# Neighbourhood attention as a software pipeline over head pairs, and two output projections in two passes

## The chip, the cores and the metric

One core of a Trainium2 chip. The time is the device time of one launch in microseconds (us): 3602.86 us is the median of three runs of the kernel before, 3601.08 the lowest and 3602.98 the highest. The profile is of one further execution.

## The reference

Two transformer blocks in float32 on 512 latent tokens ("lat") and 256 context tokens ("ctx") of width 1024. The change touches the two mixers of the first block:

```python
h_lat = rms_norm(x_lat, norm1_g[i]) * (1 + sc1) + sh1
...
out_lat, out_ctx = na_mixer(h_lat, h_ctx, w_qkv, w_o, ...)   # layer 0
out_lat, out_ctx = hgrn2_mixer(h_lat, h_ctx, w_in, ..., w_o, ...)  # layer 1
x_lat = x_lat + g1 * out_lat
x_ctx = x_ctx + cg1 * out_ctx                                # layer 0 only
x_lat = x_lat + g2 * swiglu(rms_norm(x_lat, norm2_g[i]) * (1 + sc2) + sh2, ...)
```

`na_mixer` is attention of 16 heads of 64: each latent query sees a window of 8 x 16 latent positions with a relative bias, and all 256 context keys; queries and keys are normalised per head, the softmax runs over both kinds of keys, and `o @ w_o` is the output. `hgrn2_mixer` is a gated scan in both directions of 8 heads of 128, with its own `@ w_o`. The modulation (sc1, g1 and so on) is a product of a vector with `ada_w`.

## The kernel before

All activations lie transposed (128 channels x tokens), in 8 chunks of 128 channels. A float32 product is made of reduced ones: each operand is split into a high and a low half, and TensorE does high x high, low x high and high x low. The unit of work is a **piece**: 128 output channels, whose 128 x 1024 weights come by one DMA into one of three `w_raw` buffers; ACT casts them to `w_high` (L1185), VectorE subtracts for `w_low` (L1514), and TensorE runs 8 chunks of three 128 x 512 products (L914 to L916), with context also three of 128 x 256 (L919 to L921), into PSUM banks 0 to 3. The piece's **epilogue** evicts the bank: for q, k and v it copies on ACT and VectorE, for an output projection ("res") VectorE adds into the residual X (L1588 lat, L1590 ctx), ACT squares it (L1166 `square`) and GpSimd adds the squares up (L1951, six adds), and a last product on TensorE ("ssum", L939 to L948) gives the sum for the next norm.

A Python class `Schedule` writes one list of events before anything runs. Every engine walks this list in order and emits its own part of each event; semaphores join the engines. So the order of the list is the order of each engine's queue. `piece` writes the chunks; after chunk 1 it writes the epilogue of the piece before, and `fill_ada` one step of the modulation (a weight load and two 128 x 1024 products on VectorE, L1526); after every chunk from the second on, `tick` advances the **mixer**, a generator, by some steps. `interleave` starts the mixer of one head beside the pieces of the next.

In the attention a head pair has three pieces (q, k, v), so 21 ticks, and a mixer of 32 steps (L217 to L239): `na_in` (16 DMAs per head for the bias panels); three `na_vt` (v turned on TensorE); twice `na_sum` and `na_nrm` (sum of squares of q or k on TensorE, logarithm and exponential on ACT, L1166 `rstd`, product on VectorE, L1661); nine empty steps (`NORM_STEPS`); and five query tiles, each a `na_sc`, `na_tu` and `na_va`:
- `na_sc`: scores on TensorE (L982) into two banks; per head VectorE adds the bias (L1673) and takes the maximum (L1678), ACT exponentiates with a sum (L1166 `na_p`), VectorE takes the reciprocal and scales (L1683, L1687).
- `na_tu`: turning of the probabilities (L992), copied out by ACT (L1353).
- `na_va`: product with the turned v (L1009), copied out by VectorE (L1695).

The score of a tile stands two tiles ahead of its product in the list. The mixer's results go into banks 4 to 7 in rotation; a use waits until the use four before it is read out (`mix_uses`: `na_sum` by the logarithm, `na_sc` by the exponential, `na_tu` by the copy, `na_va` by VectorE's copy).

After the eighth head pair's pieces its mixer runs with nothing beside it. Then `to_h` splits the attention's output into halves for 8 chunks (ACT L1220 to L1228, VectorE L1573, L1575), and 8 pieces `na_o` follow, then the sums and the norm. The scan stage has the same form: 8 heads of 5 pieces, a mixer of 34 steps, of which the last head's second half runs alone, `to_h`, 8 pieces `hg_o` without context, sums, norm.

```python
while self.bg_done * self.bg_slots < self.bg_steps * self.bg_used:   # tick: steps per chunk
    self.bg_done += 1
    next(self.bg, None)
```

## Time and profile before

| | |
|---|---|
| median of three runs | 3602.86 us |
| profiled execution, its own time | 3599.17 us |
| its span | 3597.40 us |
| TensorE busy | 3328.5 us, 93% |
| VectorE, ACT, GpSimd busy | 1747.3, 1273.6, 399.4 us |
| chain that ended last | TensorE 80%, VectorE 7%, ACT 5%, GpSimd 4% |
| granted clock, mean | 0.974 |

The profile calls TensorE PE (PEld for its weight loads), VectorE DVE, ScalarE ACT, GpSimd POOL and SyncE, which issues the weight loads, SP. PEclk 1.00 is 2.4 GHz. The attention's output projection begins at 522.40 us and the scan's at 1658.69.

### The profile page before, as it was taken

How to read it: one execution, taken by the hardware profiler on the slowest of the kernel's cores; microseconds unless marked ns; L12 is line 12 of the kernel's file. 1: busy time of each engine (PE TensorE's matmuls, PEld its weight loads, DVE VectorE, ACT ScalarE, POOL GpSimd, SP SyncE). 2: the span in 40 equal slices, each digit the busy share in tenths (PEclk: the TensorE clock that was granted, in tenths of full speed). 3: DMA queues.
4: the chain of work that ended last, by engine and by line, in shares of the span. 5: the costliest groups of instructions: out<-in, count | busy, mean ns of one | idle time of the engine just before them, and what ended most of it. 6: DMA issues, size and time to landing. Idle time of an engine off the chain costs nothing.

```text
span 3597.4 us, 42857 instructions
## 1 busy us (share of the span) xinstructions
PE 3328.5 (93%) x17064; PEld 2756.1 (77%) x17064; DVE 1747.3 (49%) x2602; ACT 1273.6 (35%) x1965; POOL 399.4 (11%) x400
## 2 busy tenths in 40 slices
PE   3888878999999999997999999999989999999898
PEld 3777757888887778776788878887768788877686
DVE  3666667755533676765533334343333333433333
ACT  2444443212123465554322233333332333333322
POOL 1011001000001253533000000001100000011000
PEclk7999999999999999998999999999999999999999
DMA  5322213665621211111333322222223222222132
GB/s 175 86 68 64 68 47 112 193 195 191 194 91 47 64 48 48 48 42 43 101 94 95 93 96 70 76 74 79 69 67 100 91 81 72 69 83 76 53 97 85
DMA packets 107974, 318.75 MB, mean 89 GB/s; under 512 B 28160, under 2 KB 29568, under 8 KB 107264
## 3 DMA queue, kind: packets, MB, share of 16 engines
q1 hardware_dynamic: 107776, 316.00, 28.3%
q8 instruction: 137, 2.24, 0.3%
q14 instruction: 61, 0.50, 0.0%
HBM read 313.86 MB, written 2.10 MB: 88 GB/s over the span
## 4 chain that ended last, share of the span: by engine, by line
PE 80%; DVE 7%; ACT 5%; POOL 4%; issue 3%; DMA 1%; SPq 0%; DVEq 0%; ACTq 0%
PE bank L914 20%; PE bank L916 20%; PE bank L915 20%; PE bank L919 3%; PE bank L921 3%; PE bank L920 3%; PE bank L1108 1%; DVE tmp L1560 1%; PE bank L1127 1%; PE bank L1137 1%; POOL hg_d L1994 1%; ACT L1165 1%; PE bank L1009 1%; POOL hg_d L1995 1%; PE bank L982 1%
## 5 line engine op out<-in xcount | busy, mean ns | idle before, releaser
L914 PE MATMUL bank<-h_high_lat,w_high 128*128 128x512 f32 x2752 | 1136.0, 413 | 84.5 <-DVE h_low_ctx L1566 34.6
L1514 DVE TENSOR_TENSOR w_low<-w_raw,w_high 128x1024 fp32r<-128x1024 f32 (+2 forms) x440 | 537.3, 1222 | 1125.2 <-ACT w_high L1185 1123.8
L916 PE MATMUL bank<-h_high_lat,w_low 128*128 128x512 f32 x2752 | 1082.6, 393 | 0.0
L915 PE MATMUL bank<-h_low_lat,w_high 128*128 128x512 f32 x2752 | 1082.5, 393 | 0.0
L1185 ACT CAST w_high<-w_raw 128x1024 fp32r<-128x1024 f32 (+2 forms) x440 | 451.1, 1027 | 1335.0 <-PE bank L916 858.8
L914 PEld LDWEIGHTS bank<-h_high_lat,w_high 128*128 128x128 f32 x2752 | 523.0, 190 | 195.7 <-issue 63.6
L916 PEld LDWEIGHTS bank<-h_high_lat,w_low 128*128 128x128 f32 x2752 | 522.4, 190 | 113.1
L915 PEld LDWEIGHTS bank<-h_low_lat,w_high 128*128 128x128 f32 x2752 | 524.6, 191 | 79.3 <-issue 8.2
L1526 DVE SCALAR_TENSOR_TENSOR ada_product<-w_raw,c_rows 128x1024 f32<-128x1024 f32 x192 | 246.0, 1281 | 65.5 <-DMA w_raw<-in_ada_w_dram 53.8
L1951 POOL TENSOR_TENSOR rstd<-rstd,square 128x512 f32<-128x512 f32 (+1 forms) x42 | 64.8, 1544 | 1496.9 <-ACT square L1166 1496.6
L919 PE MATMUL bank<-h_high_ctx,w_high 128*128 128x256 f32 x800 | 225.6, 282 | 0.0
L920 PE MATMUL bank<-h_low_ctx,w_high 128*128 128x256 f32 x800 | 225.5, 282 | 0.0
L921 PE MATMUL bank<-h_high_ctx,w_low 128*128 128x256 f32 x800 | 225.3, 282 | 0.0
L919 PEld LDWEIGHTS bank<-h_high_ctx,w_high 128*128 128x128 f32 x800 | 151.2, 189 | 33.1
L920 PEld LDWEIGHTS bank<-h_low_ctx,w_high 128*128 128x128 f32 x800 | 151.2, 189 | 32.9
L921 PEld LDWEIGHTS bank<-h_high_ctx,w_low 128*128 128x128 f32 x800 | 153.8, 192 | 0.0
L916 PE MATMUL bank<-u_high_lat,w_low 128*128 128x512 f32 x352 | 139.0, 395 | 0.0
L915 PE MATMUL bank<-u_low_lat,w_high 128*128 128x512 f32 x352 | 138.9, 395 | 0.0
L914 PE MATMUL bank<-u_high_lat,w_high 128*128 128x512 f32 x352 | 138.3, 393 | 0.4 <-DVE u_low_lat L1610 0.4
L2006 POOL TENSOR_TENSOR ret_rot<-head_in,cos 128x512 f32<-128x512 f32 x16 | 23.4, 1461 | 974.7 <-DVE ya_low L1886 689.1
L1166 ACT ACTIVATE na_p<-bank,na_stat 128x512 f32<-128x512 f32 (+1 forms) x96 | 58.9, 616 | 150.0 <-DVE na_stat L1678 131.1
L1165 ACT ACT_TABLE_LOAD x64 | 82.1, 1283 | 71.1 <-DVE att_stat L1864 48.8
(244 smaller groups left out, 4285.4 us busy)
## 6 DMA issues: line engine op xcount, KB each, us to landing
w_raw<-in_w_in_dram SPq DMA_DIRECT2D x176, 512.0 KB, 3.5
w_raw<-in_ada_w_dram SPq DMA_DIRECT2D x88, 512.0 KB, 3.9
w_raw<-in_ffn_in_dram SPq DMA_DIRECT2D x88, 512.0 KB, 3.6
w_raw<-in_w_ada_dram SPq DMA_DIRECT2D x48, 512.0 KB, 4.5
w_raw<-in_hg_in_dram SPq DMA_DIRECT2D x40, 512.0 KB, 3.5
w_raw<-in_ffn_out_dram SPq DMA_DIRECT2D x32, 512.0 KB, 3.6
w_raw<-in_qkv_dram SPq DMA_DIRECT2D x24, 512.0 KB, 3.6
w_raw<-in_proj_ret_dram SPq DMA_DIRECT2D x16, 512.0 KB, 3.5
```

The source lines that it names most:

```text
L914: e.matmul(lat_b, a, h[:, k, :], start=start, stop=False)
L915: e.matmul(lat_b, a, l[:, k, :], start=False, stop=False)
L916: done = e.matmul(lat_b, b, h[:, k, :], start=False, stop=stop)
L919: e.matmul(ctx_b, a, h[:, k, :], start=start, stop=False)
L920: e.matmul(ctx_b, a, l[:, k, :], start=False, stop=False)
L921: done = e.matmul(ctx_b, b, h[:, k, :], start=False, stop=stop)
L1165: e.preload_act_table_set(name)
L1166: return e.activation(out, in_, func, **kw)
L1185: e.copy(w_hi[n % 2][:, 0:p.kn * P], raw[slot][:, 0:p.kn * P]).then_inc(s_hi, 1)
L1514: e.tensor_tensor(w_lo[n % 2][:, 0:w], raw[slot][:, 0:w], w_hi[n % 2][:, 0:w].bitcast(F32), ALU.subtract).then_inc(s_lo, 1)
L1526: e.scalar_tensor_tensor(ada_x[:, :], raw[slot][:, :], 1.0, cb[:, c, :], ALU.mult, ALU.mult, accum_out=mod[layer][:, idx, k, c:c + 1]).the ...
L1951: e.tensor_tensor(RS[:, 0:w], RS[:, 0:w], sqr[(k - 1) % 2][:, 0:w], ALU.add).then_inc(s_gadd, 1)
```

## The change

The attention's mixer starts after the piece k of its own head pair (`after=1`) and becomes a pipeline of 21 steps: sums and normalisation at steps 2 to 8, the turned v at 9 to 12, tile 0 from step 10, a new tile every 4 steps; tiles 3 and 4 of a pair run in steps 1 to 10 of the next pair. The empty steps go. The score stage is cut in two: `na_sc` (product, bias, maximum) and `na_nm` one step later (reciprocal and scaling on VectorE), with the product of the tile before in the same step. VectorE's part of the normalisation of q and k becomes `na_mul`, one or two steps after `na_nrm`; the bias panels' DMAs become `na_panel` at step 2.

Both output projections run in two passes. `project` writes 8 pieces with 7 of the 8 chunks beside the last head's mixer (33 steps, and 34 of 48 ticks in the scan); the halves of the first six (seven in the scan) chunks are made at its start, of chunk 6 of the attention at the mixer's step 11. `project_last` loads chunk 8 of all outputs as one piece: per output three (or six) products into the rotating banks, a second add into X, then square and sum.

```diff
@@ -200,6 +199,35 @@
+    def project(self, which):
+        W, layer = (self.io["na_o"], 0) if which == 0 else (self.io["hg_o"], 1)
+        def first(m):
+            if m == 0:
+                self.preload()
+                self.flush()
+                for k in range(KC - 2 if which == 0 else KC - 1):
+                    self.ev("to_h", which, k)
+            self.piece(W[m, :, 0:(KC - 1) * P], KC - 1, "hc" if which == 0 else "h", ("res", m, layer, 2, None),
+                       gate=("to_h", which) if m == 0 else None)
+        return [lambda m=m: first(m) for m in range(KC)]
+    def project_last(self, which, s):
+        W = self.io["na_o"] if which == 0 else self.io["hg_o"]
+        self.preload()
+        self.flush()
+        self.ev("to_h", which, KC - 1)
+        n = len(self.pieces)
+        self.pieces.append(Piece(W[:, :, (KC - 1) * P:KC * P].rearrange("m p c -> p m c"), KC, "hc" if which == 0 else "h", ("last", which), None))
+        self.preload()
+        for m in range(KC):
+            self.ev("last", which, m, n)
+            self.feed(s, m)
+        self.preload()
     def feed(self, s, k):
         self.ev("sq", s, k)
         if k == KC - 1:
@@ -214,29 +242,44 @@
+    def na_tile(self, i, t, step):
+        if 0 <= i and 0 <= t < 5:
+            self.ev(step, i, t)
     def na_mixer(self, i):
-        self.ev("na_in", i)
-        yield
-        for g in range(3):
-            self.ev("na_vt", i, g)
+        last = i == KC - 1
+        for t in range(21 if not last else 33):
+            if t == 0:
+                self.ev("na_in", i)
+            elif t == 2:
+                self.ev("na_panel", i)
+                self.ev("na_sum", i, 0)
+            elif t in (3, 6):
+                self.ev("na_nrm", i, t // 6)
+            elif t == 4:
+                self.ev("na_mul", i, 0)
+                self.ev("na_sum", i, 1)
+            elif t == 8:
+                self.ev("na_mul", i, 1)
+            elif t in (9, 11, 12):
+                self.ev("na_vt", i, (9, 11, 12).index(t))
+            for j, at in ((i - 1, t + 21), (i, t)):
+                if j < 0 or at < 10:
+                    continue
+                turn, phase = divmod(at - 10, 4)
+                if phase == 0 and turn < 5:
+                    self.ev("na_sc", j, turn)
+                if phase == 1 and turn < 5:
+                    self.ev("na_nm", j, turn)
+                if phase == 1 and 1 <= turn < 6:
+                    self.ev("na_va", j, turn - 1)
+                if phase == 2 and turn < 5:
+                    self.ev("na_tu", j, turn)
+            if last and t == 11:
+                self.ev("to_h", 0, KC - 2)
             yield
-        for j in range(2):
-            self.ev("na_sum", i, j)
-            yield
-            self.ev("na_nrm", i, j)
-            yield
-        for _ in range(NORM_STEPS):
-            yield
-        for s in range(5 + 2):
-            if s < 5:
-                self.ev("na_sc", i, s)
-                yield
-            if s >= 2:
-                self.ev("na_va", i, s - 2)
-                yield
-            if 1 <= s <= 5:
-                self.ev("na_tu", i, s - 1)
-                yield
     def hg_mixer(self, i):
         self.ev("hg_gate", i)
@@ -392,14 +435,9 @@
         self.first_shift()
         self.preload(2)
         self.norm(0, 0, 0)
-        self.interleave([self.na_pieces(i) for i in range(KC)], [(self.na_mixer(i), 32) for i in range(KC)], 3 * (KC - 1))
-        self.preload(2)
-        for k in range(KC):
-            self.ev("to_h", 0, k)
-        for m in range(KC):
-            self.piece(io["na_o"][m], KC, "hc", ("res", m, 0, 2, 1), gate=("to_h", 0) if m == 0 else None)
-        self.flush()
-        self.preload(2)
+        self.interleave([self.na_pieces(i) for i in range(KC)], [(self.na_mixer(i), 21 if i < KC - 1 else 33) for i in range(KC)], 21,
+                        tail=self.project(0), tail_chunks=33, after=1)
+        self.project_last(0, 1)
         self.norm(1, 0, 3)
         self.ada_rate = 2
         self.ffn(0, 1, 2)
@@ -407,14 +445,8 @@
         self.norm(2, 1, 0)
         self.ev("hg_init")
         self.interleave([self.hg_pieces(i) for i in range(HG_HEADS)], [(self.hg_mixer(i), 34) for i in range(HG_HEADS)], 5 * (KC - 1),
-                        tail_chunks=4 * (KC - 1), after=2)
-        self.preload(2)
-        for k in range(KC):
-            self.ev("to_h", 1, k)
-        for m in range(KC):
-            self.piece(io["hg_o"][m], KC, "h", ("res", m, 1, 2, 3), gate=("to_h", 1) if m == 0 else None)
-        self.flush()
-        self.preload(2)
+                        tail=self.project(1), tail_chunks=2 * (KC - 1) + 34, after=2)
+        self.project_last(1, 3)
         self.norm(3, 1, 3)
         angles = self.angles()
         next(angles)
...
@@ -656,7 +694,15 @@
                 n_low += KC
                 n_part += KC * (2 if HAS_CTX[ev[1]] else 1)
-        RES_OF = {1: (0, 2), 2: (0, 5), 3: (1, 2), 4: (1, 5), 5: (2, 2), 6: (3, 2)}
+        RES_OF = {2: (0, 5), 4: (1, 5), 5: (2, 2), 6: (3, 2)}
+        def res_done(s, k):
+            if s == 1:
+                return s_lc, k + 1
+            if s == 3:
+                return s_ll, KC + k + 1
+            return (ctx_free if HAS_CTX[s] else lat_free)[by_epi[("res", k, *RES_OF[s], s)]]
         s_nmask, s_panel = sem("s_na_mask"), [sem("s_panel0"), sem("s_panel1")]
...
@@ -696,6 +742,8 @@
             v = nth[ev]
             if kind == "shm":
                 return []
+            if kind == "last":
+                return [(s_ll, v), (s_lc, v)] if ev[1] == 0 else [(s_ll, v)]
             if kind == "shift":
                 return [(s_mod, mod_nth[(0, 0)])] if ev[1] == 0 else []
             if kind == "ssum":
@@ -838,7 +889,7 @@
                     slot, use = raw_use[ev]
                     free_raw(ev)
                     e.dma_start(raw[slot][:, :], io["shift_w"][g, quarter]).then_inc(s_raw[slot], 16)
-                elif kind == "na_in":
+                elif kind == "na_panel":
                     i = ev[1]
                     for hh in range(2):
                         if i > 0:
@@ -922,6 +973,24 @@
                     if stop:
                         done.then_inc(s_mm, 1)
+                elif kind == "last":
+                    _, which, m, n = ev
+                    a, b = w_hi[n % 2][:, m * P:(m + 1) * P], w_lo[n % 2][:, m * P:(m + 1) * P]
+                    if m == 0:
+                        e.wait_ge(s_lo, n + 1)
+                        e.wait_ge(s_tl, 2 * KC if which == 0 else 3 * KC)
+                    h, l = HhL[:, KC - 1, :], HlL[:, KC - 1, :]
+                    out = bank(ev, 0)[:, :]
+                    e.matmul(out, a, h, start=True, stop=False)
+                    e.matmul(out, a, l, start=False, stop=False)
+                    done = e.matmul(out, b, h, start=False, stop=True)
+                    if which == 0:
+                        h, l = HhC[:, KC - 1, :], HlC[:, KC - 1, :]
+                        out = bank(ev, 1)[:, 0:CTX]
+                        e.matmul(out, a, h, start=True, stop=False)
+                        e.matmul(out, a, l, start=False, stop=False)
+                        done = e.matmul(out, b, h, start=False, stop=True)
+                    done.then_inc(s_last if m < KC - 1 else s_mm, 1)
                 elif kind == "shift":
                     _, n, g, quarter = ev
                     slot, use = raw_use[ev]
@@ -1219,6 +1287,8 @@
                             act(h[:, k, :], tmp[k % 2][:, lo:lo + w], ACT.Identity, bias=mod[layer][:, idx, k, col:col + 1]).then_inc(s_nh, 1)
                 elif kind == "to_h":
                     _, which, k = ev
+                    if k == 0:
+                        e.wait_ge(s_mm, to_h_from[which])
                     if which == 0:
                         e.wait_ge(s_no, 5 * (k + 1))
                         e.copy(HhL[:, k, :], OL[:, k, :]).then_inc(s_th, 1)
@@ -1577,6 +1647,18 @@
                         e.wait_ge(s_th, 2 * KC + k + 1)
                         e.tensor_tensor(HlL[:, k, :], YL[:, k, :], HhL[:, k, :].bitcast(F32), ALU.subtract).then_inc(s_tl, 1)
+                elif kind == "last":
+                    _, which, m, n = ev
+                    layer = which
+                    e.wait_ge(s_mod, mod_nth[(layer, 2)])
+                    e.wait_ge(*((s_last, (KC - 1) * which + m + 1) if m < KC - 1 else (s_mm, n + 1)))
+                    e.wait_ge(*lat_free[by_epi[("res", m, layer, 2, None)]])
+                    e.scalar_tensor_tensor(XL[:, m, :], mix_bank[(ev, 0)][:, :], mod[layer][:, 2, m, 0:1], XL[:, m, :],
+                                           ALU.mult, ALU.add).then_inc(s_ll, 1)
+                    if which == 0:
+                        e.wait_ge(*ctx_free[by_epi[("res", m, layer, 2, None)]])
+                        e.scalar_tensor_tensor(XC[:, m, :], mix_bank[(ev, 1)][:, 0:CTX], mod[layer][:, 2, m, 1:2], XC[:, m, :],
+                                               ALU.mult, ALU.add).then_inc(s_lc, 1)
                 elif kind == "epi":
                     n, p = ev[1], pieces[ev[1]]
                     lat_b, ctx_b = banks[n % 2][:, :], banks[2 + n % 2][:, 0:CTX]
@@ -1676,6 +1758,10 @@
                         else:
                             e.wait_ge(s_nsc, job + 1)
                         e.tensor_reduce(ss[:, 0:n], b[:, :].rearrange("p (a c) -> p a c", a=n), AX_X, ALU.max, negate=True).then_inc(s_nmax, 1)
+                elif kind == "na_nm":
+                    _, i, ti = ev
+                    n = 1 if ti < 4 else 2
+                    w = 512 // n
                     for hh in range(2):
                         job = 2 * (nth[ev] - 1) + hh
                         pp, ss = na_p[job % 3], na_stat[job % 4]
```

Three places of the order. First ACT, in the steady attention, from a tile's copies to the normalisation's logarithms (`rstd`), of the kernel before:

```order
L1353 COPY na_pt<-bank 128x512 x2
L1166 ACTIVATE na_p,na_stat<-bank,na_stat 128x256 x4
L1353 COPY na_pt<-bank 128x512 x4
L1185 CAST w_high<-w_raw 128x1024
L1251 COPY na_v<-bank 128x256 x4
L1166 ACTIVATE square<-na_q 128x768
L1166 ACTIVATE square<-na_k 128x768
L1166 ACTIVATE rstd<-bank,vectors 128x512
```

and of the change:

```order
L1235 ACTIVATE rstd<-rstd 128x256
L1423 COPY na_pt<-bank 128x512 x2
L1235 ACTIVATE na_p,na_stat<-bank,na_stat 128x256 x4
L1235 ACTIVATE rstd<-bank,vectors 128x512
L1235 ACTIVATE rstd<-rstd 128x512
L1235 ACTIVATE rstd<-bank,vectors 128x256
L1235 ACTIVATE rstd<-rstd 128x256
L1254 CAST w_high<-w_raw 128x1024
L1321 COPY na_v<-bank 128x256 x4
```

Before, 4 copies, a cast and a piece's epilogue stood between the last exponentials of one pair and the next logarithm; now tile 4's four exponentials of one pair stand directly ahead of the logarithm and exponential of the next pair's k.

Second VectorE, at the piece's start in the steady attention, before:

```order
L1661 SCALAR_TENSOR_TENSOR na_q<-na_q,small,rstd 128x768
L1661 SCALAR_TENSOR_TENSOR na_k<-na_k,vectors,rstd 128x768
L1514 TENSOR_TENSOR w_low<-w_raw,w_high 128x1024
L1599 COPY na_q<-bank 128x256
L1526 SCALAR_TENSOR_TENSOR ada_product,mod<-w_raw,c_rows 128x1024 x2
L1673 TENSOR_TENSOR bank<-bank,na_bias 128x256
L1678 TENSOR_REDUCE na_stat<-bank 128x1
L1673 TENSOR_TENSOR bank<-bank,na_bias 128x256
L1678 TENSOR_REDUCE na_stat<-bank 128x1
```

and now:

```order
L1773 TENSOR_SCALAR na_p<-na_p,na_stat 128x512
L1735 COPY na_vt<-bank 128x256
L1584 TENSOR_TENSOR w_low<-w_raw,w_high 128x1024
L1681 COPY na_q<-bank 128x256
L1596 SCALAR_TENSOR_TENSOR ada_product,mod<-w_raw,c_rows 128x1024 x2
L1755 TENSOR_TENSOR bank<-bank,na_bias 128x256
L1760 TENSOR_REDUCE na_stat<-bank 128x1
L1755 TENSOR_TENSOR bank<-bank,na_bias 128x256
L1760 TENSOR_REDUCE na_stat<-bank 128x1
L1769 RECIPROCAL na_stat<-na_stat 128x1
```

The score's add and maximum stand behind w_low, a copy and the ada products in both; before, this was the first tile of a pair, now it is the second, and the scaling of the tile before stands ahead.

Third VectorE at the end of the attention's output projection, before (L1588 and L1590 are the adds into X, L1560 the norm):

```order
L1526 SCALAR_TENSOR_TENSOR ada_product,mod<-w_raw,c_rows 128x1024 x2
L1588 SCALAR_TENSOR_TENSOR x_lat<-bank,mod,x_lat 128x512
L1590 SCALAR_TENSOR_TENSOR x_ctx<-bank,mod,x_ctx 128x256
L1526 SCALAR_TENSOR_TENSOR ada_product,mod<-w_raw,c_rows 128x1024 x2
L1535 TENSOR_TENSOR mod<-mod,vectors 128x16
L1588 SCALAR_TENSOR_TENSOR x_lat<-bank,mod,x_lat 128x512
L1590 SCALAR_TENSOR_TENSOR x_ctx<-bank,mod,x_ctx 128x256
L1514 TENSOR_TENSOR w_low<-w_raw,w_high 128x1024 x2
```

and now (L1670 and L1672 are the first pass's adds, L1656 and L1660 those of the second, L1643 the halves of chunk 8):

```order
L1596 SCALAR_TENSOR_TENSOR ada_product,mod<-w_raw,c_rows 128x1024 x2
L1605 TENSOR_TENSOR mod<-mod,vectors 128x16
L1670 SCALAR_TENSOR_TENSOR x_lat<-bank,mod,x_lat 128x512
L1672 SCALAR_TENSOR_TENSOR x_ctx<-bank,mod,x_ctx 128x256
L1643 TENSOR_TENSOR h_low_lat<-o_lat,h_high_lat 128x512
L1645 TENSOR_TENSOR h_low_ctx<-o_ctx,h_high_ctx 128x256
L1584 TENSOR_TENSOR w_low<-w_raw,w_high 128x1024
L1656 SCALAR_TENSOR_TENSOR x_lat<-bank,mod,x_lat 128x512
L1660 SCALAR_TENSOR_TENSOR x_ctx<-bank,mod,x_ctx 128x256
L1656 SCALAR_TENSOR_TENSOR x_lat<-bank,mod,x_lat 128x512
```

The adds of eight outputs came one per piece, and now stand a second time, one after the other, behind the last chunk's halves.

## Rows read from the trace of the kernel before

**Rows 1.** Windows: stretch, length, busy us of each engine (instructions), PEclk, DMA share, GB/s.
```profile
239.10:290.70 51.60, 45.48 (x324) 37.38 (x323) 33.01 (x68) 24.57 (x53) 5.84 (x8) 1.00 0.25 70
477.70:522.40 44.70, 25.09 (x180) 17.93 (x179) 25.61 (x57) 24.12 (x56) 4.35 (x6) 0.84 0.03 6
522.40:590.00 67.60, 67.60 (x385) 59.82 (x386) 50.19 (x67) 16.34 (x29) 11.06 (x6) 0.98 0.38 121
...
1615.20:1658.70 43.50, 21.74 (x125) 19.15 (x124) 32.97 (x47) 23.79 (x38) 23.23 (x30) 0.76 0.02 4
1658.70:1703.90 45.20, 45.20 (x193) 37.28 (x194) 16.14 (x20) 11.69 (x15) 7.72 (x6) 0.96 0.25 78
```
**Rows 2.** TensorE's waits in one period: engine, line, releaser, total us, times, longest.
```profile
PE bank L992 <- ACT na_p L1166: 1.6, 1, 1.6
PE bank L992 <- DVE na_p L1687: 1.3, 2, 1.0
```
**Rows 3.** Timeline of TensorE, same period: start, us, line, operation, [idle before].
```profile
239.10 2.00 PE L982 MATMUL bank<-na_k,na_q 64*128 64x256 f32 x16
...
251.59 1.04 PE L992 MATMUL bank<-matrices,na_p 128*128 128x128 f32 x8
...
283.37 0.39 PE L914 MATMUL bank<-h_high_lat,w_high 128*128 128x512 f32 x1
...
284.40 0.39 PE L914 MATMUL bank<-h_high_lat,w_high 128*128 128x512 f32 x1
```
**Rows 4.** Timeline of VectorE, same period.
```profile
240.34 0.43 DVE L1673 TENSOR_TENSOR bank<-bank,na_bias 128x256 f32<-128x256 f32 x1 [2.27 <-PE bank L982]
...
243.66 0.49 DVE L1687 TENSOR_SCALAR na_p<-na_p,na_stat 128x512 f32<-128x512 f32 x1
...
253.98 1.22 DVE L1514 TENSOR_TENSOR w_low<-w_raw,w_high 128x1024 fp32r<-128x1024 f32 x1
...
255.46 1.21 DVE L1526 SCALAR_TENSOR_TENSOR ada_product<-w_raw,c_rows 128x1024 f32<-128x1024 f32 x1
...
257.86 0.43 DVE L1673 TENSOR_TENSOR bank<-bank,na_bias 128x256 f32<-128x256 f32 x1
```
**Rows 5.** Timeline of ACT, same period.
```profile
264.02 0.48 ACT L1166 ACTIVATE na_p<-bank,na_stat 128x256 f32<-128x256 f32 x1 [2.10 <-DVE na_stat L1678]
...
279.19 0.69 ACT L1166 ACTIVATE rstd<-bank,vectors 128x512 f32<-128x512 f32 x1 [4.25 <-PE bank L965]
```
**Rows 6.** Timeline of TensorE in both tails.
```profile
488.46 3.78 PE L982 MATMUL bank<-na_k,na_q 64*128 64x256 f32 x16 [5.41 <-DVE na_k L1661]
...
522.40 0.77 PE L914 MATMUL bank<-h_high_lat,w_high 128*128 128x512 f32 x1 [3.81 <-DVE h_low_ctx L1575]
...
592.43 1.56 PE L947 MATMUL bank<-square,matrices 128*128 128x512 f32 x4 [0.99 <-ACT square L1166]
...
1658.69 0.77 PE L914 MATMUL bank<-h_high_lat,w_high 128*128 128x512 f32 x1 [7.82 <-DVE h_low_lat L1578]
...
1705.60 1.12 PE L947 MATMUL bank<-square,matrices 128*128 128x512 f32 x2 [0.71 <-ACT square L1166]
```
**Rows 7.** Timeline of VectorE, attention's output projection.
```profile
521.24 0.69 DVE L1573 TENSOR_TENSOR h_low_lat<-o_lat,h_high_lat 128x512 fp32r<-128x512 f32 x1
...
575.88 0.74 DVE L1588 SCALAR_TENSOR_TENSOR x_lat<-bank,mod,x_lat 128x512 f32<-128x512 f32 x1
576.54 0.48 DVE L1590 SCALAR_TENSOR_TENSOR x_ctx<-bank,mod,x_ctx 128x256 f32<-128x256 f32 x1
...
578.19 2.87 DVE L1526 SCALAR_TENSOR_TENSOR ada_product<-w_raw,c_rows 128x1024 f32<-128x1024 f32 x1
```
**Rows 8.** Timeline of GpSimd, adds of squares in both projections.
```profile
578.13 1.84 POOL L1951 TENSOR_TENSOR rstd<-rstd,square 128x768 f32<-128x768 f32 x1 [6.42 <-ACT square L1166]
...
1700.25 1.29 POOL L1951 TENSOR_TENSOR rstd<-rstd,square 128x512 f32<-128x512 f32 x1 [2.00 <-ACT square L1166]
```
**Rows 9.** Timeline of VectorE, last head of the scan.
```profile
1618.26 1.10 DVE L1760 TENSOR_TENSOR hg_qb<-hg_qb,hg_q 128x512 f32<-128x512 f32 x1
```

More of the change, by code:

```diff
@@ L38 @@
 LEVELS = [64, 32, 16, 8, 4, 2, 1]
-NORM_STEPS = 9
 LAG = 3
@@ L69, in __init__ @@
         self.src, self.kn, self.rhs, self.epi, self.gate = src, kn, rhs, epi, gate
-        self.ctx = rhs in ("hc", "uc")
+        self.ctx = rhs in ("hc", "uc") and epi[0] != "last"
 class Schedule:
@@ L586, in build @@
         s_th, s_tl = sem("s_o_high"), sem("s_o_low")
+        s_last, s_ll, s_lc = sem("s_last_bank"), sem("s_last_lat"), sem("s_last_ctx")
         s_uh, s_ul = sem("s_u_high"), sem("s_u_low")
@@ L617, in build @@
         by_epi = {p.epi: n for n, p in enumerate(pieces)}
+        for n, p in enumerate(pieces):
+            if p.epi[0] == "last":
+                lat_free[n] = lat_free[n - 2]
+        to_h_from = {p.gate[1]: n for n, p in enumerate(pieces) if p.gate is not None and p.gate[0] == "to_h"}
         raw_use, raw_before, lines = {}, {}, []
@@ L825, in _ @@
                     free_raw(ev)
-                    e.dma_start(raw[slot][:, 0:p.kn * P], p.src).then_inc(s_raw[slot], 16)
+                    dst = raw[slot][:, 0:p.kn * P]
+                    if p.epi[0] == "last":
+                        dst = dst.rearrange("p (m c) -> p m c", c=P)
+                    e.dma_start(dst, p.src).then_inc(s_raw[slot], 16)
                 elif kind == "ada":
@@ L1191, in _ @@
                     else:
-                        n = by_epi[("res", k, *RES_OF[s], s)]
-                        e.wait_ge(*(ctx_free if HAS_CTX[s] else lat_free)[n])
+                        e.wait_ge(*res_done(s, k))
                     if k >= 3:
@@ L1654, in _ @@
                                   mix_bank[(ev, 0)][:, 0:n * P].rearrange("p (a c) -> p a c", c=P)).then_inc(s_nvtc, 1)
-                elif kind == "na_nrm":
+                elif kind == "na_mul":
                     _, i, j = ev
```

## The prediction

> **What bounds the kernel now.** The page first: TensorE is busy for 93% of the span and holds 80% of the chain that ended last, so time is won only where TensorE waits or runs at its lower clock. The change touches two stages, so the next view is the table by windows [rows 1]. One period of the attention over a head pair takes 51.60 us, of which TensorE is busy for 45.48: 6.1 us per pair are waits. Then come the two places where attention or scan has no projection left beside it: 44.70 us with TensorE busy for 25.09 at a mean granted clock of 0.84, and 43.50 us with 21.74 busy at 0.76. The output projection behind the first (67.60 us) has no idle time, the scan's takes 45.20 without any [rows 1]. The waits of one period [rows 2] are small ones on ACT and VectorE, each because the score, exponential, transpose and product of one tile follow each other closely. The timelines give prices [rows 3 to 9].
>
> Time to be won: 6.1 x 7 in the attention, about 20 us of idle TensorE in each lonely tail. What it costs is read from the order listings: more steps on VectorE and ACT between a score and its transpose.
>
> **One head pair.** A chunk with context takes 1.03 us (283.37 to 284.40), so 24 chunks take 24.8; with the mixer's own matmuls and the breaks TensorE needs 44.2 at full speed, and the 51.6 leave 7.4 for waits and refills. The change cuts the mixer's 14 breaks in the chunks into 17; a break loses about 0.2, so TensorE needs 44.84. The waits I take by walking the new order with the durations of the rows:
> - Tile 0: the maxima of its second half stand behind a copy of the turned v. A tile's chain on VectorE and ACT, from the first add (240.34) to the last scaled p (243.66 + 0.49), takes 3.8 [rows 4] and a little for the first score's signal, 4.04 in all; between score and transpose the new order gives TensorE two chunks and a product, 3.4 of work [rows 3]. Wait: 1.0 with the copy.
> - Tile 1: VectorE reaches the add behind w_low, a copy and the two ada products, 253.98 to 257.86, 3.9 long [rows 4], and is 1.8 late for a score that is issued in the middle of these. 1.8 + 4.04 - 3.4, less the part in which the first half's transposes run (0.4): 2.0.
> - Tile 2: the same chain with nothing ahead of it: 0.24.
> - Tile 3: ada products again, VectorE 2.4 late; here the wait shows at the product of tile 2, whose bank is freed by tile 3's exponentials: 2.5.
> - Tile 4: the product of tile 3 takes a bank that the next pair's k sum frees with its first logarithm. On ACT that row (279.19, 0.69) now stands behind tile 4's four exponentials, 0.48 each [rows 5], 1.9 together, and the first of these behind VectorE's maxima: 2.4.
>
> Together 8.1 against 7.4. Steps at nothing: the split of the score stage itself (the same rows on VectorE), the panel load as an event of its own two steps later (SP waits there for the previous pair's bias adds; three raw buffers of weights stand loaded ahead, and if that cover is gone a load of some 3.5 us shows). A period becomes 44.84 + 8.1 = 52.95, **+1.3; seven pairs, +9**.
>
> **The attention's tail.** From 477.70 to the end of the first statistics (592.43 + 1.56) are 116.3 now [rows 1, 6]. What goes: the 44.7 of the last pair alone, and 8 of 64 chunks (67.6 becomes 56 x 1.034 = 57.9). What comes: the last pair's own matmuls beside the first pass, 23.3 (at full clock, against the 25.09 that were part slow). Waits in the first pass, walked in the same way, 19 in all: at its start ACT and VectorE make the high and low halves of six chunks, 0.93 each on VectorE [rows 7], 3.2 before the first matmul and 1.4 at the last pair's first score; 3.65 at the seventh chunk, whose two halves come late behind other work; and in the last pair's tiles 2.4, 5.3, 0.2 and 2.6, since the new normalisation stands in VectorE's queue behind w_low, the eviction of the piece before (0.66 + 0.39, by 575.88, 576.54 and 576.93) and ada.
>
> Then the second pass, which can hide behind nothing: 2.3 for the last eviction, the halves of chunk 7 and the signals; 1.15 w_low; 1.03 for the first output's matmuls; two evictions at 1.05; one square 1.03; then six adds on GpSimd at 1.84 [rows 8], because before, the adds ran beside the projection one per 8.3 us and now the squares come every 1.05; and the 1.56 of the sum: 20.2, against 4.1 from the last matmul to the same point today. GpSimd's row of adds, 11 us, is what is late next. All in all 23.3 + 57.9 + 19 + 20.2 = 120.4: **+4**.
>
> At one place the trace and a rule go apart. The ada product takes 1.22 (255.46) but 2.87 beside an add of GpSimd (578.19 beside 578.13) [rows 4, 7, 8], while the eviction at 575.88 ran without such an add. The sum takes the evictions as not lengthened. The Trainium skill (SBUF — State Buffer, Who interferes with whom) says that a VectorE instruction with two inputs from SBUF contends with a GpSimd instruction that reads SBUF, and one with at most one such input doesn't; the eviction reads one input from PSUM, so by it the sum stands. The upper bound is an eviction that waits for an add each time, as the ada row does: six evictions at 1.65 more would hide all but about 4 us behind the adds. That end is in the range.
>
> **The scan's tail.** From 1615.20 to the end of its statistics (1705.60 + 1.12) are 91.5 now [rows 1, 6]. After: 0.9 earlier, since one product step moves away from the start; 7.5 of wait at the first output chunk: its low half stands on VectorE behind the last head's gates, whose last row ends at 1619.4 [rows 9], with a w_low of 1.1 and a copy of 0.4 now ahead of that, so it is ready at 1620.9 + 0.7 and a signal, while TensorE is there at 1614.3. First pass 38.2 (45.2 less 1.6 of lower clock, for 64 chunks, times 56); the last head's own matmuls 15.7 (counted at full speed; 21.74 x 0.76 = 16.5 is the bound above); waits 2.8 and that 1.6 again; then the second pass with six adds of 1.29 [rows 8]: 1.65 + 1.15 + 0.6 + 2 x 0.66 + 0.65 + 7.7 + 1.1 = 14.3, say 14.5. Sum 79.4: -12. VectorE is filled to 91% there (33.0 of the stretch alone and 16.1 of the projection's [rows 1], in some 54); I allow 2 for what it delays: **-10**.
>
> **The sum.** +9 + 4 - 10 = +3. The profiled execution took 3599.17 (its span 3597.40); the median of the runs is 3602.86, 3.7 above it. So the change gives 3602 by the profiled execution, **3606 by the median**. 0.2% (7.2 us) is about what a measurement of this kernel can tell from no change: 3595.7 to 3610.1.
>
> Unknown and bounded: no row shows to_h copies beside projection pieces. Below: they cost nothing, -8 (3.2 + 1.4 + 3.65); above: all six chunks run before any piece matmul, 6 x 0.93 = 5.6 and as much again on ACT, +3.
>
> **Rivals.**
> 1. *TensorE's clock falls in the first passes (slower).* After the 5.41 wait the score took 3.78 for 16 matmuls against 2.00 [rows 3, 6]; the window around it had a granted clock of 0.84. The rows behind that wait ran at 1.2 GHz. The walk has waits of 5.3 and 3.65 in the first pass and ten of 2 to 3 in the steady periods. At that level a chunk costs 2.06 instead of 1.03; if 10 to 20 chunks of the attention's first pass run so, that is +10 to +20. It decides if waits like that of 488.46 come more than once in the first pass, with less than full work between them. The Trainium skill (TensorE: Matmul & The Clock Gate, Part 1) says the clock follows how busy TensorE has been recently; row 488.46 agrees. Against it: in the period of today waits of 1.6 leave the clock at 1.00 [rows 1, 2]. Time: 3606 + 16 = 3622.
> 2. *The pipeline hides its waits (faster).* The score now stands before the previous tile's product, so that VectorE and ACT have a tile's time to work. If the waits per pair are 3 instead of 8.1, the seven pairs give -36 to my sum, and the tail some -5: 3567 to 3575; I take 3572. For it: VectorE is busy for only 33.0 of 51.6 and ACT for 24.6 [rows 1]. Against it: the ada products and w_low stand in one piece of 3.9.
> 3. *The attention comes out even and only the scan gains (faster).* -12 alone: 3591. For it: my waits err by 1 us per pair easily, which is 7 us.
> 4. *The change does not do what it says:* the last pair's tiles stay behind the first pass, because the halves of the sixth and seventh chunk are needed by it. The order listing puts them beside it; I give this nothing of its own.
>
> **Chances.** My walk 0.40; clock 0.24; hidden waits 0.16; even 0.18; the rest 0.02. The first case spreads by 7 or so to either side of 3606: 0.03 of it falls below the band, 0.27 in it, 0.10 above; of the fourth case a third falls into the band. Faster 0.31, same 0.34, slower 0.35. The likeliest case's own range is 3597 to 3614. The range from 3580 to 3626 leaves out most of rival 2 below and a little of rival 1 above.
>
> **What would show it.** In the profile after: a period of the attention of 52 to 54 us (47 to 48 would be rival 2); TensorE waits behind the maxima of the tile that follows an ada product, and at a product of tile 3 for the logarithm of the next k sum; no lonely tail; about 10 us of GpSimd adds between the last piece and the sum, in both stages; a wait near 7.5 at the first chunk of the scan's projection. A granted clock clearly under 0.95 in the attention's first pass would make rival 1 right. I am wrong if the period falls under 50.

## The result and the profile after

The changed kernel takes 3606.7 us (median of 20 runs, 3597.06 to 3612.62), the kernel before 3601.51 in the same sessions (20 runs): ratio 1.0015, 95% interval 1.0008 to 1.0021, so about 5 us slower. The profiled execution has a span of 3604.3 against 3597.4, 6.9 more.

Two milestones split the difference: TensorE's first product of the first FFN (the swiglu block) comes at 617.71 instead of 599.62, +18.1; that of the second FFN at 1719.47 instead of 1711.31, +8.2. So the attention loses 18.1, and between the milestones 9.9 come back. The edited part of the scan gives more than that: at the last wait ahead of it the shift is already 19.9, so from there to the second FFN 11.8 come back.

```profile
1582.31 1.13 PE L1055 MATMUL bank<-hg_x 128*128 128x128 f32 x8 [1.68 <-DVE hg_x L1790]
```
```profile
1602.23 1.13 PE L1124 MATMUL bank<-hg_x 128*128 128x128 f32 x8 [1.68 <-DVE hg_x L1876]
```

The first line is of the kernel before, the second the same step of the changed one. The 1.8 between the first FFN and this step stand in code that the change leaves as it is; so milestones of single executions can differ by 1 to 2 us without an edit.

The table by windows of the changed kernel answers to [rows 1]; columns are the same. The first four are periods over a head pair, from one pair's score to the same score of the next. Then come the first and the second pass of the attention's projection, and the second pass of the scan's, whose row ends before its last product (1713.54, 1.92 long):

```profile
231.49:283.49 52.00, 46.46 (x325) 37.07 (x323) 33.03 (x68) 24.87 (x53) 5.86 (x8) 1.00 0.23 69
283.49:337.08 53.59, 48.02 (x325) 38.24 (x323) 33.77 (x69) 24.88 (x53) 5.86 (x8) 0.97 0.23 71
337.08:389.06 51.98, 46.44 (x324) 37.06 (x322) 33.02 (x68) 24.85 (x53) 5.85 (x8) 1.00 0.22 65
389.06:442.62 53.56, 48.04 (x325) 38.32 (x323) 33.10 (x68) 24.88 (x53) 5.86 (x8) 0.97 0.22 70
487.10:587.95 100.85, 86.90 (x532) 73.22 (x530) 63.02 (x121) 30.24 (x65) 4.39 (x6) 0.90 0.26 76
587.95:612.20 24.25, 14.86 (x57) 11.05 (x56) 13.31 (x22) 9.48 (x18) 10.92 (x6) 0.79 0.20 64
...
1698.70:1713.80 15.10, 7.85 (x28) 5.53 (x28) 9.22 (x12) 7.03 (x10) 7.65 (x6) 0.87 0.00 0
```

The period is 52.8 in the mean, but it alternates: 52.0 at a clock of 1.00, 53.6 at 0.97. The waits of a period at either clock are the same; they answer to [rows 2]:

```profile
PE bank L1061 <- DVE na_p L1773: 2.4, 3, 1.3
PE bank L1078 <- ACT rstd L1235: 2.1, 1, 2.1
PE bank L1078 <- ACT na_p L1235: 0.9, 1, 0.9
```

5.4 us where the kernel before had 6.1. The middle line is the product of a pair's tile 3 that waits for the next pair's normalisation. ACT's timeline there shows why, and TensorE's row what it releases:

```profile
379.04 0.48 ACT L1235 ACTIVATE na_p<-bank,na_stat 128x256 f32<-128x256 f32 x1
...
379.49 0.70 ACT L1235 ACTIVATE rstd<-bank,vectors 128x512 f32<-128x512 f32 x1
```
```profile
374.16 0.59 PE L1034 MATMUL bank<-square,matrices 128*128 128x256 f32 x2
...
380.24 1.09 PE L1078 MATMUL bank<-na_pt,na_vt 128*64 128x128 f32 x16 [2.14 <-ACT rstd L1235]
```

The logarithm's input was ready with the sum at 374.75 (374.16 + 0.59); it started at 379.49, behind the fourth exponential.

The lower clock of every second period stands in one place, directly behind this wait. First the stretch around the wait at 380.24, in a period at 1.00, then around the same wait one period later, in smaller steps:

```profile
377.00:389.80 12.80, 10.66 (x86) 9.13 (x87) 9.03 (x18) 7.03 (x19) 0.00 (x0) 1.00 0.27 83
```
```profile
422.00:428.00 6.00, 6.00 (x38) 4.76 (x36) 1.98 (x4) 3.17 (x8) 0.73 (x1) 1.00 0.75 266
428.00:434.00 6.00, 3.86 (x32) 2.89 (x31) 3.24 (x9) 4.25 (x13) 0.00 (x0) 0.95 0.01 3
434.00:438.00 4.00, 4.00 (x20) 3.51 (x20) 3.32 (x5) 1.98 (x6) 0.00 (x0) 0.65 0.23 57
438.00:442.60 4.60, 4.60 (x39) 3.92 (x37) 2.24 (x4) 0.80 (x2) 0.00 (x0) 1.00 0.49 164
```
```profile
432.26 1.09 PE L1078 MATMUL bank<-na_pt,na_vt 128*64 128x128 f32 x16 [2.14 <-ACT rstd L1235]
433.28 0.69 PE L965 MATMUL bank<-h_high_lat,w_high 128*128 128x512 f32 x1
...
435.26 0.63 PE L965 MATMUL bank<-h_high_lat,w_high 128*128 128x512 f32 x1
```

The chunk behind the wait takes 1.98 (433.28 to 435.26) instead of 1.03.

TensorE's tail of the attention, to compare with [rows 6]:

```profile
490.25 0.76 PE L965 MATMUL bank<-h_high_lat,w_high 128*128 128x512 f32 x1 [3.13 <-DVE h_low_ctx L1645]
506.36 0.80 PE L965 MATMUL bank<-h_high_lat,w_high 128*128 128x512 f32 x1 [3.42 <-DVE h_low_ctx L1645]
...
533.88 1.94 PE L1061 MATMUL bank<-matrices,na_p 128*128 128x128 f32 x8 [4.79 <-DVE na_p L1773]
...
590.25 0.60 PE L984 MATMUL bank<-h_high_lat,w_high 128*128 128x512 f32 x1 [2.30 <-issue]
592.14 0.63 PE L984 MATMUL bank<-h_high_lat,w_high 128*128 128x512 f32 x1
...
607.88 2.90 PE L1013 MATMUL bank<-rstd,matrices 128*128 128x512 f32 x4 [7.09 <-POOL rstd L2037]
610.57 1.63 PE L1016 MATMUL bank<-square,matrices 128*128 128x512 f32 x4
```

The sum (607.88) waits for GpSimd's six adds, which stand in one row, while an eviction on VectorE beside them keeps its length:

```profile
596.42 11.31 POOL L2037 TENSOR_TENSOR rstd<-rstd,square 128x768 f32<-128x768 f32 x6 [69.48 <-ACT square L1235]
```
```profile
597.52 0.74 DVE L1656 SCALAR_TENSOR_TENSOR x_lat<-bank,mod,x_lat 128x512 f32<-128x512 f32 x1
```

And the scan's projection begins with the wait that was forecast (7.5), here 6.21, where before 7.82 stood at the end of 43.5 us without projection products:

```profile
1641.24 0.77 PE L965 MATMUL bank<-h_high_lat,w_high 128*128 128x512 f32 x1 [6.21 <-DVE h_low_lat L1648]
```

### The profile page after: what moved, and what is told of

It is laid out like the page before. It is cut to its first block, busy times and chain, and to the rows that moved or that the text cites. A ratio compares the mean times of both kernels' runs of the same rounds, so it can differ in the third digit from the quotient of the medians.

```text
span 3604.3 us, 42909 instructions
## 1 busy us (share of the span) xinstructions
PE 3344.7 (93%) x17064; PEld 2759.2 (77%) x17064; DVE 1750.0 (49%) x2628; ACT 1276.4 (35%) x1967; POOL 403.0 (11%) x400
## 4 chain that ended last, share of the span: by engine, by line
PE 78%; DVE 8%; ACT 5%; POOL 4%; issue 4%; DMA 1%; SPq 0%; DVEq 0%; ACTq 0%
PE bank L965 20%; PE bank L967 19%; PE bank L966 19%; PE bank L970 3%; PE bank L971 2%; PE bank L972 2%; PE bank L1177 1%; DVE tmp L1630 1%; PE bank L1196 1%; PE bank L1061 1%; PE bank L1206 1%; POOL hg_d L2081 1%; POOL hg_d L2080 1%; ACT L1234 1%; DVE ada_product L1596 1%
## 5 line engine op out<-in xcount | busy, mean ns | idle before, releaser
L1584 DVE TENSOR_TENSOR w_low<-w_raw,w_high 128x1024 fp32r<-128x1024 f32 (+3 forms) x442 | 537.5, 1217 | 1160.7 <-ACT w_high L1254 1159.6
L1254 ACT CAST w_high<-w_raw 128x1024 fp32r<-128x1024 f32 (+3 forms) x442 | 451.8, 1023 | 1332.2 <-PE bank L967 861.4
L1596 DVE SCALAR_TENSOR_TENSOR ada_product<-w_raw,c_rows 128x1024 f32<-128x1024 f32 x192 | 236.3, 1231 | 64.1 <-DMA w_raw<-in_ada_w_dram 52.5
```

What stands on the lines that cost most here:

```text
L1254: e.copy(w_hi[n % 2][:, 0:p.kn * P], raw[slot][:, 0:p.kn * P]).then_inc(s_hi, 1)
L1584: e.tensor_tensor(w_lo[n % 2][:, 0:w], raw[slot][:, 0:w], w_hi[n % 2][:, 0:w].bitcast(F32), ALU.subtract).then_inc(s_lo, 1)
L1596: e.scalar_tensor_tensor(ada_x[:, :], raw[slot][:, :], 1.0, cb[:, c, :], ALU.mult, ALU.mult, accum_out=mod[layer][:, idx, k, c:c + 1]).the ...
```

## The experiments

Each time below stands against the kernel before on the same chip. First the change in parts.

**Only the scan's projection in two passes.** The attention's mixer and projection are those of the kernel before.

> Only the scan's projection runs in two passes; the attention is as before. Theory (each stage's share as the two traces show it, +18 in the attention and -10 in the scan): 10 us under the kernel before, some 3591.5. Rival (the scan's gain is only there because the attention ends late, or it is lost again in the next stage): within 3 us of the kernel before, 3601.

Measured: 3586.52 us (5 runs) against 3600.78, ratio 0.9964 (0.9951 to 0.9976). The second FFN begins at 1700.18, 11.1 before (12.1 from the step of the scan shown above, which here comes 1.0 late), and the span is 12.7 shorter. The scan's gain is real, and stays: theory, with 14 us by the medians where 10 were expected.

**Only the attention's pipeline.**

```diff
-                        tail=self.project(0), tail_chunks=33, after=1)
-        self.project_last(0, 1)
+                        tail_chunks=33, after=1)
+        for k in range(KC): self.ev("to_h", 0, k)
+        for m in range(KC): self.piece(io["na_o"][m], KC, "hc", ("res", m, 0, 2, 1), ...)
```

> Only the attention's pipeline; both projections in one pass, so that the last pair's tiles run alone. Theory (the pipeline costs 1.3 us per pair, +9; alone, the last pair has its sums and normalisation behind it, where the kernel before waits 8 to 10 us): a period of 52.8 us, time +0 to +3, 3601 to 3605. Rival (the pipeline is free or gains, and all of the +18 comes from the two passes): a period of 51.6 or less, 3592 to 3594.

Measured: 3606.96 us, ratio 1.0017 (1.0008 to 1.0026), first FFN at 606.19. The period is 52.5 in the mean of six (125.46 to 440.74), so the rival (free) falls. The time lies above the theory's 3601 to 3605: the stretch without projection products, from the last piece's end to the projection's first product, did not become shorter by 8, but longer, 47.13 us for 45.60 (476.80 to 522.40), with the sums gone from it. Of its waits 10.8 stand at the transposes, for the scaling, with nothing between to cover them, and the clock is 0.77 instead of 0.84:

```profile
480.80:527.93 47.13, 28.74 (x210) 21.29 (x211) 26.35 (x64) 25.47 (x65) 4.36 (x6) 0.77 0.03 7
```
```profile
PE bank L1071 <- DVE na_p L1783: 10.8, 5, 2.9
```

**Only the attention's projection in two passes,** with the old mixer beside it.

> Only the attention's projection in two passes, with the attention's mixer as before, 32 steps beside the first 33 chunks; the halves of seven chunks at the start. Theory (the second pass costs 20 us, the first gives 44.7 + 9.6 back and takes 23.3, and waits of 8 to 12): -2 to +4, 3600 to 3606. Rival (the waits of the last pair beside the first pass are 19 or more whatever the order of its steps): +8 to +11, about 3611.

Measured: 3608.61 us, ratio 1.0021 (1.0012 to 1.0031), first FFN at 609.79. Its first pass (479.0 to 579.8) takes 100.80, the changed kernel's 100.85: the rival was nearer, though TensorE is idle for 15.5 of it (100.80 - 85.32 busy), not 19. With either order of the mixer's steps, the last pair beside an output projection takes the same time, here with two waits of 5.2. The parts come to 6.6 + 10.2 = 16.8 of the 18.1 at the first FFN; the 1.3 that are left are within what two executions differ by.

**The second pass inside the first.** The products of the 8th chunk of 5 (6) outputs come as a piece of their own right behind these outputs' first pass, and the last 3 (2) pieces take 8 chunks.

```diff
+SECOND = (5, 6)
-            self.piece(W[m, :, 0:(KC - 1) * P], KC - 1, ...)
+            if m < SECOND[which]:
+                self.piece(W[m, :, 0:(KC - 1) * P], KC - 1, ...)
+            if m == SECOND[which] - 1:
+                self.project_last(which, ...)
+            if m >= SECOND[which]:
+                self.piece(W[m], KC, ...)
```

> The changed kernel, with the second pass moved into the first: the 8th chunk of the first 5 (scan: 6) outputs is added right behind them, and the last 3 (2) pieces take all 8 chunks. Theory (the exposed second pass with its row of GpSimd adds costs 24.3 - 4 in the attention and 15.1 - 3 in the scan, and nothing else hangs on it): 27 to 32 us under the changed kernel, 3575 to 3580. Rival (the adds on GpSimd come beside ada products and the evictions in a row hold up TensorE, so half comes back): 10 to 16 under it, 3591 to 3597.

Measured: 3594.43 us, ratio 0.9979 (0.9970 to 0.9988), 12 under the changed kernel; first FFN at 607.64 (10.1 earlier), the scan 5.1 more. The theory's size was wrong by its own arithmetic: the exposed pass holds 8 chunks of products, 8.3 us, which stay wherever they stand. 24.3 - 4.1 - 8.3 - 2.05 = 9.9 comes close to the measured 10.1, the last term being a new wait for an eviction, which the rival had named:

```profile
569.82 0.50 PE L1000 MATMUL bank<-h_high_lat,w_high 128*128 128x512 f32 x1 [2.05 <-DVE x_lat L1672]
```

The time lies in the rival's range, but four fifths of what the theory missed in the attention (8.3 of some 10) are the products and not the rival's reason. In the scan two waits for a w_low (2.51 and 1.13) are new.

Then the waits of the period, one at a time.

**The logarithm ahead of the exponentials.**

```diff
-            elif t in (3, 6):
-                self.ev("na_nrm", i, t // 6)
+            elif t in (3, 5):
+                self.ev("na_nrm", i, t // 5)
```

> The changed kernel with one move: the logarithms of the next pair's k sums one step earlier, ahead of tile 4's exponentials on ACT. Theory (the product of tile 3 waits 2.1 us per pair for a bank that this logarithm frees): that wait goes in all 7 pairs, 12 to 15 us under the changed kernel, 3592 to 3595, period near 50.8. Rival (the wait moves on: the exponentials then come 2 us later, and tile 4's transposes wait as long): 0 to 3 under it, period 52 to 52.8.

Measured: 3584.81 us (5 runs) against 3600.91, ratio 0.9952 (0.9938 to 0.9965): 21 under the changed kernel (16 under the kernel before, the changed one 5 over it). Two of its periods, and ACT's order:

```profile
283.80:333.57 49.77, 46.39 (x324) 37.07 (x322) 32.94 (x70) 25.04 (x54) 6.66 (x8) 1.00 0.24 72
333.57:383.30 49.73, 46.33 (x323) 37.09 (x322) 32.65 (x69) 24.89 (x54) 5.87 (x8) 1.00 0.23 72
```
```profile
362.32 0.69 ACT L1235 ACTIVATE rstd<-bank,vectors 128x512 f32<-128x512 f32 x1 [1.63 <-PE bank L1034]
...
365.17 0.48 ACT L1235 ACTIVATE na_p<-bank,na_stat 128x256 f32<-128x256 f32 x1 [0.69 <-DVE na_stat L1760]
```

The wait is gone without a successor: the two other waits of the period are still 2.4 and 0.9, and every period is at 1.00. So the gain was more than the wait: 2.14 of idle time, and 0.8 (half of 53.6 - 52.0) of lower clock, 2.94 x 7 = 21. Theory and rival both missed the second term.

**The ada products behind a tile's scaling.**

```diff
+ADA_AT = {'na_q': 5, 'na_k': 3, 'na_v': 3}
+                if k == ADA_AT.get(epi[0]):
+                    self.fill_ada(self.ada_rate)
```

> The changed kernel with the ada products of the attention's pieces after chunk 3 (k, v) or 5 (q) instead of chunk 1, so behind the scaling of a tile and not ahead of its maxima. Theory (VectorE comes late to tiles 1 and 3 because of ada): the waits of 1.7 at tile 1's transposes and 0.9 at tile 2's product go, 14 to 18 us under the changed kernel, 3589 to 3593. Rival (any place for 2.4 us of VectorE is a wait somewhere, or the weights behind ada in the raw buffers come late): within 4 us of the changed kernel, with the wait at another tile or at a piece's first chunk.

Measured: 3601.5 us (11 runs), ratio 0.9999 (0.9990 to 1.0007): 5 under the changed kernel, where 14 to 18 were expected, so nearer to the rival. The waits at tiles 1 and 3 went, as the theory said, but part of the time was handed on to the logarithm's wait, 2.14 before and 2.9 to 3.7 now:

```profile
377.26 1.88 PE L1082 MATMUL bank<-na_pt,na_vt 128*64 128x128 f32 x16 [3.15 <-ACT rstd L1239]
```
```profile
325.47:377.26 51.79, 47.72 (x323) 38.17 (x323) 33.27 (x70) 24.98 (x54) 5.87 (x8) 0.97 0.23 70
```

And now the clock is lower in every period (0.94 to 0.97), not in every second one. In the mean of six periods (125.16 to 439.11) TensorE is idle for 4.2 instead of 5.5, but busy for 48.1 instead of 47.2, which takes most of the gain back.

**Both moves; both with the second pass inside.**

> Both moves. Theory (the two waits are independent): the sum of the two gains, 26 to 33 us under the changed kernel, 3574 to 3581, period near 48.5. Rival (both wait on the same full VectorE queue): not more than the larger of the two.

> Both moves and the second pass inside the first. Theory: the gains add: 12 more than with both moves alone, 3562 to 3569. Rival (the first pass is full): the hidden second pass gives less than 5 more.

Measured: 3576.54 us, ratio 0.9928 (0.9915 to 0.9940), some 30 under the changed kernel, with a period of 48.2; and 3568.93, ratio 0.9910 (0.9897 to 0.9924).

```profile
313.26:409.66 96.40, 93.09 (x645) 74.14 (x645) 65.81 (x138) 49.80 (x107) 11.75 (x16) 1.00 0.25 75
```

This row holds two periods. By periods, the logarithm's move gives 3.0 (52.8 to 49.8), the ada's alone 0.5 (52.3), both 4.6: the time is in the theory's range, but the waits are not independent. Without the logarithm's wait, the ada move keeps more of what it wins. The inner second pass gives 8 of the 12 by the medians, with intervals that overlap; the milestones put it at 7.5 by the first FFN (591.38 to 583.89) and 11.0 by the second (1693.06 to 1682.11).

**Two waits of the tails,** on top of these. First ada in the output projection after chunk 2 or 4. In the kernel without it, VectorE's timeline ahead of the 4.8 wait reads:

```profile
500.22 0.69 DVE L1780 TENSOR_REDUCE na_stat<-bank 128x1 f32<-128x512 f32 x1
502.65 1.09 DVE L1604 TENSOR_TENSOR w_low<-w_raw,w_high 128x896 fp32r<-128x896 f32 x1 [1.74 <-ACT w_high L1274]
503.66 0.74 DVE L1690 SCALAR_TENSOR_TENSOR x_lat<-bank,mod,x_lat 128x512 f32<-128x512 f32 x1
504.32 0.48 DVE L1692 SCALAR_TENSOR_TENSOR x_ctx<-bank,mod,x_ctx 128x256 f32<-128x256 f32 x1
504.71 1.22 DVE L1616 SCALAR_TENSOR_TENSOR ada_product<-w_raw,c_rows 128x1024 f32<-128x1024 f32 x1
...
505.96 1.22 DVE L1616 SCALAR_TENSOR_TENSOR ada_product<-w_raw,c_rows 128x1024 f32<-128x1024 f32 x1
...
507.31 0.49 DVE L1793 TENSOR_SCALAR na_p<-na_p,na_stat 128x512 f32<-128x512 f32 x1
```

> Both moves and the hidden second pass, and in the attention's output projection the ada products after chunk 2 (even pieces) or 4 (odd ones). Theory (the scaling of the last pair's tile 2 waits on VectorE behind a w_low, an eviction and 2.4 us of ada, TensorE 4.8 for it): the wait falls to 2.4 or less, 2 to 4 us under the kernel with hide_ada_nrm, about 3566. Rival (w_low's own wait for the cast sets it): the wait stays over 4, no difference.

Measured: 3559.09 us, ratio 0.9883 (0.9866 to 0.9899): 10 less, not 2 to 4. The wait fell to 2.38 as forecast, and the waits of tiles 1 and 4 (0.78 and 1.44) went too.

```profile
502.71 1.22 PE L1082 MATMUL bank<-matrices,na_p 128*128 128x128 f32 x8 [2.38 <-DVE na_p L1794]
```

The rest is again the clock. From the projection's first product to the first FFN, without the edit and with it:

```profile
463.77:583.89 120.12, 100.93 (x587) 84.08 (x587) 79.64 (x140) 40.49 (x81) 16.55 (x12) 0.90 0.24 77
```
```profile
462.75:574.32 111.57, 96.89 (x586) 80.91 (x587) 79.59 (x140) 40.26 (x81) 16.53 (x12) 0.93 0.26 83
```

Of 8.6 us, 4.5 are idle time (19.2 to 14.7) and 4.0 TensorE's own time at a higher clock. Another 1.0 stands ahead of this stretch, where the edit changes nothing.

Second, the last scan head's gates (`hg_b`) five steps later:

> As res_ada, and the last scan head's gate products five steps later, so behind the halves of the projection's first chunk on VectorE. Theory (the 6.2 us at the scan's first output chunk are VectorE's queue ahead of the first low half): the wait falls to 1 or 2, 3 to 5 us under res_ada, about 3562. Rival (the late gate products then hold up the scan's own steps, which must end before the last pieces): the time comes back as a wait at the scan's products, no difference.

Measured: 3556.78 us, ratio 0.9877 (0.9862 to 0.9891): 2 less, which these intervals do not tell from no difference. The wait fell from 6.21 to 3.91 only, and other waits of the scan grew (at the states' products from 0.79 to 1.45, and a new one of 1.03):

```profile
1590.99 0.47 PE L989 MATMUL bank<-h_high_lat,w_high 128*128 128x512 f32 x1 [3.91 <-DVE h_low_lat L1672]
```

The second FFN begins 2.8 earlier (1670.63 to 1667.83), but 1.9 of that are there at the first FFN already (574.32 to 572.39), ahead of the edit. So the rival, that the time comes back, holds for most of it. The last two versions are the fastest, 1.2% under the kernel before.

## Why the prediction was right, and where its parts were not

Forecast 3606, measured 3606.7. That the two agree so closely is partly luck. The forecast was +3 on a median of three runs, 3602.86; over twenty runs the kernel before has 3601.51, and the change is +5.2. The mechanism was a loss in the attention and a gain in the scan, and both are in the trace, but the loss was 18.1 for a forecast 13.

- **The period.** Forecast 52.95, measured 52.8 in the mean. The last piece with the product behind it ended 9.4 later (477.7 to 487.1) for a forecast 9, 2.1 of it the last wait for the logarithm. The places were right: tile 0 (forecast 1.0, measured 0.7), tile 1 (2.0 and 1.7), tile 2 (0.24 and 0), tile 3 at the product of tile 2 (2.5 and 0.9), tile 3's product behind the logarithm (2.4 and 2.14). But 8.1 of waits was too much for what is 5.4; the sum held by luck, because two other terms make up for it. TensorE's own time in a period at full clock is 46.5, not 44.84 (before it was 45.5, not 44.2; more breaks cost 1.0, not 0.64), and the clock costs 0.8, which the sum has at nothing. So +1.2 = -0.6 of idle time + 1.0 of breaks + 0.8 of clock.
- **Rival 1, the clock,** got 0.24 and was put in the first pass. By the prediction's own sign (a clock clearly under 0.95 there) it came true, 0.90, and it came in every second period too. Its price of 10 to 20 us did not come on top, for the waits were smaller: TensorE is idle for 13.9 of the first pass where 19 were forecast (by the rows 3.13 + 3.42 + 0.68 + 0.37 + 4.79 + 1.16 + 0.28), and busy for 86.9 where 57.9 + 23.3 = 81.2 were. The length, 100.85 for a forecast 100.2, is right by these two errors. The forecast's case and the rival's were not exclusive, as the prediction treated them.
- **The second pass.** Forecast 20.2, measured 24.25: the mechanism (halves, evictions, six adds in a row) was right, the step that failed is its prices for TensorE. The granted clock is 0.79 over the pass. Behind the wait of 2.3 the first two outputs took 1.89 and 1.83 instead of 1.03 (590.25, 592.14, 593.97), so that the adds begin 0.9 late, although the first product comes 1.2 early (2.30 for 2.3 + 1.15). The largest part is the sum, 2.8: it has two products, and the forecast counted one, 1.56. Both stand behind the adds now and, after 7.1 of idle time, take 4.3 (607.88 to 612.20). From 477.7 the tail lost 18.1 - 9.4 = 8.7 where 4 was forecast, and the attention 18, not 13. In the kernel before, the product that the forecast left out stands ahead of the last square, and no wait shows at it:

```profile
589.99 1.45 PE L944 MATMUL bank<-rstd,matrices 128*128 128x512 f32 x4
```

- **Evictions and adds.** The evictions took 0.74 to 0.75 beside GpSimd's running adds, as at 575.88 without one [rows 7], so the upper bound didn't come. The trace agrees with the rule that the prediction weighed (the Trainium skill, SBUF — State Buffer, Who interferes with whom), by which an instruction with at most one input from SBUF does not contend with GpSimd.
- **The scan.** The walk gave -12, and -10 with an allowance of 2 for VectorE's queue. The edited part gave -11.8 here and -12.1 alone, so the allowance was not needed; -9.9 between the milestones is as near to -10 only because 1.8 were lost ahead of that part. Inside it, the wait was shorter (6.21 for 7.5), and the second pass longer, 16.8 for 14.5 (1698.70 to 1713.54 + 1.92), with a second product of the sum here too. The six adds took 8.04 for 7.7.
- **Rivals 2 and 3** fell: no period was under 51.9, and the attention did not come out even. But rival 2's reason was half right: what stood against it was one place in ACT's queue and one in VectorE's, and with both moved the period is 48.2.

That the changed kernel's period is longer because of the order of a few instructions on ACT and VectorE, and not because of the pipeline, is shown by the two moves. How much of the 48.2 is owed to the pipeline is not shown: the ada move was not run with the old mixer. That the clock falls behind the logarithm's wait is shown by the rows and by the run without that wait. Why it falls behind only every second one, with the same waits in each period, stays open; it is not tied to the pair, for with the pipeline alone two periods in a row stayed at 1.00 (51.96 and 52.21, from 125.46 on).

## What to carry to other kernels

When stages of two work items are interleaved on in-order engines, look at every buffer in rotation for the instruction that frees it, and what stands ahead of that one in its queue: one logarithm behind four exponentials cost 3.0 us of each period, with the clock, about as much as the two other waits together (3.3). A second pass over outputs costs little more than its products if other products stand behind it, and is exposed with its whole chain (evictions, squares, sums) if it comes last. A wait removed is only won if the next wait doesn't take it: test such moves alone and together.

## What was not expected of the hardware

A wait's price can be more than its length: removing 2.14 us of idle time in a period gave 3.0, because the granted clock then stayed at 1.00 in every period. And the changed kernel's 20 runs spread over 15.6 us, those of the kernel before over 6.5. The spread goes with the granted clock: the two fastest runs (3597.06 and 3597.68) have a mean of 0.975, the two slowest (3612.44 and 3612.62) of 0.970. Why the clock differs from one execution to the next is not shown.
